# Half of the scaled one-hot rows of a gate phase made by ScalarE instead of VectorE

## The diff under test

ScalarE makes the scaled one-hot rows of the last 4 tokens of each group of 8; VectorE keeps those of the first 4. ScalarE has no comparison here: it takes the distance of the column number from the index, abs(column - index), and then relu(gate - gate x distance), which is the gate at distance 0 and zero elsewhere. The negated indices and gates are copied once in each layer. ScalarE makes the rows of group g + 1 ahead of its copies of group g. TensorE waits for either engine's rows by a semaphore of its own. The pool of semaphores of this stage grows from 57 to 60.

```diff
+        ACT_GT = 4
+        SELN, GATEN = SSF[:, 3 * DENSE:4 * DENSE], MACCf[:, 2176:2176 + DENSE]
+        FAR = MACCf[:, 2560:2560 + ACT_GT * P].rearrange("p (r n) -> p r n", r=ACT_GT)
...
                         for j in range(GT):
-                            pe.wait_ge(s["onehot"], GT * g + j + 1)
+                            if j < GT - ACT_GT:
+                                pe.wait_ge(s["onehot"], (GT - ACT_GT) * g + j + 1)
+                            else:
+                                pe.wait_ge(s["onehot_act"], ACT_GT * g + j - (GT - ACT_GT) + 1)
...
+                    act.wait_ge(s["selt"], 1)
+                    nc.scalar.activation(SELN, SELT[:, 0, :], ACT.Copy, scale=-1.0)
+                    nc.scalar.activation(GATEN, SELT[:, 2, :], ACT.Copy, scale=-1.0).then_inc(s["negated"], 1)
+                    act.wait_ge(s["negated"], 1)
+
+                    def act_onehots(g):
+
+                        if g >= 2:
+                            act.wait_ge(s["g_done"], g - 1)
+                        act.wait_ge(s["onehot_act"], ACT_GT * g)
+                        first = g * GT + GT - ACT_GT
+                        for j in range(ACT_GT):
+                            nc.scalar.activation(FAR[:, j, :], IOTA, ACT.Abs, bias=SELN[:, first + j:first + j + 1])\
+                                .then_inc(s["onehot_far"], 1)
+                        for j in range(ACT_GT):
+                            tok = first + j
+                            act.wait_ge(s["onehot_far"], ACT_GT * g + j + 1)
+                            nc.scalar.activation(OHB[g % 2][:, GT - ACT_GT + j, :], FAR[:, j, :], ACT.Relu,
+                                                 bias=SELT[:, 2, tok:tok + 1], scale=GATEN[:, tok:tok + 1])\
+                                .then_inc(s["onehot_act"], 1)
+
+                    act_onehots(0)
                     for g in range(GROUPS):
+                        if g + 1 < GROUPS:
+                            act_onehots(g + 1)
                         c, at = divmod(g * GT, GC32)
...
                         nc.vector.tensor_tensor(OHA[:, r:r + GT, :], bl(SELT[:, 1, tok:tok + GT], P), bc(IOTA, GT), ALU.is_equal)
-                        for j in range(GT):
+                        for j in range(GT - ACT_GT):
                             nc.vector.tensor_scalar(OHB[g % 2][:, j, :], IOTA, SELT[:, 0, tok + j:tok + j + 1],
                                                     SELT[:, 2, tok + j:tok + j + 1], ALU.is_equal, ALU.mult)\
                                 .then_inc(s["onehot"], 1)
```

More of the change, by code:

```diff
@@ L211, in build @@
         pools = [[ctx.enter_context(nc.semaphore(f"stage{n}_{k}")) for k in range(size)]
-                 for n, size in enumerate((57, 40, 40))]
+                 for n, size in enumerate((60, 40, 40))]
         assert all([x.num for x in pool] == list(range(pool[0].num, pool[0].num + len(pool))) for pool in pools)
@@ L1938, in stage_experts @@
                         " row_used started chain dots acted tick dif exp picked turned selt"
-                        " onehot g_done g_used g_saved g_stored0 g_stored1 g_back0 g_back1 gated loads")
+                        " onehot onehot_far onehot_act negated g_done g_used g_saved g_stored0 g_stored1 g_back0 g_back1 gated loads")
             tables = [I["peer_u"].rearrange("l e d -> (l e) d"), I["peer_v"].rearrange("l e d -> (l e) d")]
```

## The program it belongs to

```python
def block(hx):                                   # 128 tokens
    ...
    best_s, pos = lax.top_k(cand_s, PEER_TOPK)
    idx = jnp.take_along_axis(cand_i, pos, axis=-1)      # first index * 128 + second index
    gate = jax.nn.softmax(best_s, axis=-1)
    act = jax.nn.gelu(jnp.einsum('thkd,td->thk', exp_u[idx], hx).astype(F32), approximate=False)
    return jnp.einsum('thk,thkd->td', (gate * act).astype(hx.dtype), exp_v[idx])
```

## Where the time went without the edit

| | before |
|---|---|
| time, median of 3 | 4849.85 us (4847.77 to 4850.95) |
| profiled execution, own time | 4844.33 us |
| its span in the trace | 4842.5 us |
| TensorE matmul busy | 4115.0 us (85%) |
| VectorE busy | 2865.8 us (59%) |
| ScalarE busy | 1511.8 us (31%) |
| granted TensorE clock, mean | 0.934 |

### Profiler output for the unedited kernel

How to read it: one execution, slowest core, us unless ns; L and a number is a source line. 1 busy time by engine, 2 the same in 40 slices (tenths; PEclk the granted TensorE clock), 3 DMA queues, 4 the chain that set the end, 5 groups by cost and what they waited for, 6 DMA issues and landing times. The chain is left out here.

```text
span 4842.5 us, 62927 instructions
## 1 busy us (share of the span) xinstructions
PE 4115.0 (85%) x20824; PEld 3449.0 (71%) x20824; DVE 2865.8 (59%) x5634; ACT 1511.8 (31%) x2994; POOL 1772.6 (37%) x1392
## 2 busy tenths in 40 slices
PE   6888788788879959999878887887888799599998
PEld 4566577677668857888645765776776788588886
DVE  4113458455258996678942134584552589966788
ACT  4333433232331112224443344332323311122244
POOL 2244154343432403344432542543334324034443
PEclk8999998899989999999989999988999899999999
DMA  5333231000326928999753332210003279199997
GB/s 190 114 114 114 96 106 62 5 5 1 135 83 249 341 90 303 360 360 363 294 176 109 131 106 100 96 60 5 5 1 135 89 269 337 71 333 355 356 370 281
DMA packets 335074, 819.38 MB, mean 169 GB/s; under 512 B 29548, under 2 KB 109500, under 8 KB 332732
## 3 DMA queue, kind: packets, MB, share of 16 engines
q1 hardware_dynamic: 258772, 530.74, 31.0%
q0 software_dynamic: 73728, 268.47, 14.8%
q10 hardware_dynamic: 2304, 16.78, 0.8%
HBM read 791.15 MB, written 24.74 MB: 168 GB/s over the span
## 5 line engine op out<-in xcount | busy, mean ns | idle before, releaser
L298 POOL TENSOR_TENSOR weight_ring_low<-weight_ring,weights_high 128x512 fp32r<-128x512 f32 x608 | 825.2, 1364 | 1325.4 <-ACT weights_high L270 1324.7
L2033 PE MATMUL bank<-work,weight_ring 128*128 128x256 f32 x4096 | 905.1, 379 | 1.6 <-ACT gates_z L2130 1.6
L2033 PEld LDWEIGHTS bank<-work,weight_ring 128*128 128x128 f32 x4096 | 777.9, 190 | 110.5 <-issue 1.9
L270 ACT ACTIVATE weights_high<-weight_ring 128x512 fp32r<-128x512 f32 x672 | 414.5, 630 | 794.2 <-PE bank L323 539.0
L1448 PE MATMUL bank<-weight_ring 128*128 128x128 f32 x2880 | 393.6, 294 | 54.7 <-ACT weight_ring L1535 23.6
L322 PE MATMUL bank<-weights_high,h_features_high 128*128 128x512 f32 x960 | 387.7, 404 | 57.2 <-POOL weight_ring_low L298 35.5
L1448 PEld LDWEIGHTS bank<-weight_ring 128*128 128x128 f32 x2880 | 367.9, 206 | 91.9 <-ACT weight_ring L1531 36.1
L2049 PE MATMUL bank<-expert_low,expert_gates_split 128*128 128x512 f32 x1024 | 401.4, 392 | 0.0
L323 PE MATMUL bank<-weights_high,h_features_low 128*128 128x512 f32 x960 | 382.5, 398 | 0.0
L326 PE MATMUL bank<-weight_ring_low,h_features_high 128*128 128x512 f32 x960 | 382.0, 398 | 0.0
L1421 POOL TENSOR_TENSOR weight_ring<-weight_ring,layer_tables 128x512 f32<-128x512 f32 x168 | 215.2, 1300 | 377.6 <-DVEq L1644 202.2
(11 more groups left out here) (397 smaller groups left out, 8165.9 us busy)
## 6 DMA issues: line engine op xcount, KB each, us to landing
weight_ring<-in_peer_u_columns_dram SPq DMA_DIRECT2D x256, 512.0 KB, 6.2
weight_ring<-in_peer_v_dram SPq DMA_DIRECT2D x256, 512.0 KB, 5.9
weight_ring<-in_w_in_dram SPq DMA_DIRECT2D x208, 512.0 KB, 5.4
weight_ring<-in_w_mod_dram SPq DMA_DIRECT2D x32, 1024.0 KB, 5.2
weight_ring<-in_w_branch_dram SPq DMA_DIRECT2D x48, 512.0 KB, 6.9
weight_ring<-in_w_mod_dram SPq DMA_DIRECT2D x32, 512.0 KB, 6.6
weight_ring<-in_peer_wq_dram SPq DMA_DIRECT2D x32, 512.0 KB, 5.5
merged<-gate_matrix_rest SPq DMA_DIRECT2D x32, 512.0 KB, 8.8
```

What stands on the lines that cost most here:

```text
L270: nc.scalar.activation(WH[:, k % HIGHS, :], RW[:, j, k, :], ACT.Copy).then_inc(s["high"], 1)
L298: ops.tensor_tensor(RWL[:, j, k, :], RW[:, j, k, :], WH[:, k % HIGHS, :].bitcast(F32), ALU.subtract)\
L2033: mm = nc.tensor.matmul(PS[4 + p % 2][:, b * DENSE:(b + 1) * DENSE], UR[:, q % RB, k * P:(k + 1) * P], HTF[:, k, :], start=(k == 0), stop= ...
```

## Forecast, written ahead of the run

VectorE bounds the gate phase, then ScalarE: 64 x (3.85 - 3.15) - 2, about 43 us saved, giving 4806 us. Range: low end 4782 us with VectorE the limit again; high end second activations at 0.40 us each, no time given.

## Measured

The edit saved 0.64% of the run time.

| | before | after |
|---|---|---|
| time, median | 4849.86 us (4847.77 to 4850.95) | 4818.77 us (4814.45 to 4821.46) |
| ratio to before, 95% interval | | 0.9936 [0.9918, 0.9953] |
| profiled execution, own time | 4844.33 us | 4814.45 us |
| its span in the trace | 4842.5 us | 4812.6 us |
| gate phase, first and second layer | 123.7 and 123.6 us | 109.4 and 109.4 us |

The change makes the kernel 31 us faster (by the interval 23 to 40 us). A gate phase is taken here from the start of its first wide comparison on VectorE to the end of the last copy on ScalarE; the two phases are 14.2 us shorter each, 28.4 us together, and the spans of the profiled executions differ by 29.9 us.

A forecast was written before the change was run, and what follows sets the result against it.

The forecast's parts named there:

- VectorE bounds the phase: Gate phase before the change: VectorE's cycle of 3.85 us holds no idle time, over 64 cycles in two layers.
- Half of the scaled rows is about 1.07 us: VectorE in each group: four of eight scaled rows leave, half of 2.12 us, leaving a cycle of 2.78 us.
- ScalarE becomes the limit: Gate phase after the change: ScalarE's cycle of 3.1 us before allowances exceeds VectorE's 2.78 us.
- the hand-over from VectorE through TensorE and back: Gate phase: rival for the three-row run, this loop sets the cycle; 4835 us, no chance given.
- ScalarE's cycle is 3.15 us: ScalarE in each group: eight activations about 2.4 us, copies 0.72 us, and 0.05 us allowed for the second activations.
- an allowance of 0.05 us: ScalarE in each cycle: allowed for the second activations' two operands for each partition and semaphore wait, which no row prices.
- high end: Slow end of the forecast range: ScalarE's second activations at 0.40 us each; no total time given.
- The copies were counted at their length, 0.72 us: ScalarE in each group: the copies add 0.72 us to about 2.4 us of activations.
- Loads of tables as the way to be slower: ScalarE in each group: two table loads of 1.28 us, cycle 5.7 us, time about 4970 us; chance 5%.
- What is saved in the phase is saved at the end: Gate phase to kernel end: its saving, about 43 us, carries through to the kernel's time.
- the ring of expert weights: Gate phase: this ring can fill early, given as the reason that the phase's saving reaches the end.

## Looking back

### Why the prediction was right in its mechanism and too high in the gain

The main cause of the outcome: in the gate phase VectorE was the limit, at 3.85 us for a group of eight tokens; half of its scaled rows taken away leaves it 2.82 us of work, but the same rows on ScalarE, with its copies and stores, cost 3.39 us, so ScalarE became the limit. Of 1.03 us taken from VectorE in each group, 0.46 us is saved once the phase has settled. The last group's wide comparison starts 102.5 us after the first in place of 118.7, 16.2 us earlier; from there to the end of the phase it takes 7.0 us in place of 5.0, which leaves 14.2 us for each phase. The two phases are 28.4 us shorter, the kernel 31 us faster (23 to 40 us), where about 43 us were forecast (4849.85 less 43 is 4807; 4806 was written).

- *VectorE bounds the phase.* Right: it was busy for 123.26 of 123.70 us, and with the four rows taken away and made by nobody the kernel took 4786.98 beside 4846.31 us.
- *Half of the scaled rows is about 1.07 us.* Right but for a little: without ScalarE's rows a group took 2.82 us, 1.03 us less, not 2.78.
- *ScalarE becomes the limit.* Right: ScalarE is busy for 105.55 of 109.50 us and has no waits in an ordinary cycle. With one row given back to VectorE a group took 3.08 us, VectorE ran without waits and ScalarE waited for it 0.34 us; the time was 4801.64 us. If the hand-over from VectorE through TensorE and back had been the limit, more work on VectorE could not have helped.
- *ScalarE's cycle is 3.15 us.* This term was mis-sized: 3.39 us. Four distances take 1.17 us where 1.2 us were estimated. Four scaled rows take 1.54 us where 1.2 us and an allowance of 0.05 us stood: they carry two operands for each partition, the gate and the negated gate, and the activations that served as the price carry one. With the scale made a constant, and the semaphore waits kept, they fell from 0.48 to 0.39 us each and a group from 3.39 to 3.02 us. The Trainium skill, page "ScalarE: Activation LUTs", section "What ACT_TABLE_LOAD costs", says that each such pointer operand adds about 93 ns to an activation; the traces agree, with 0.09 us. The forecast had this case, second activations at 0.40 us each, as its high end; they start about 0.385 us apart.
- The copies were counted at their length, 0.72 us; the time from their start to the next activation's is 0.53 us, since successive activations overlap (copies from 1753.23 to 1753.87, the next activation from 1753.76). That was 0.19 us too much, and by luck hid part of the error above.
- *What the estimate left out:* ScalarE also starts a store to HBM once in four groups. It first waits for its own copies and then takes 0.34 us to start the transfer, which made that cycle 3.83 us in place of 3.24, 0.15 us for each group on average. As long as ScalarE had 3 us to spare in each group this cost nothing: before, groups with a store took 3.85 us like the others. With the stores started by SyncE every cycle was 3.24 us once the phase had settled, and the phase 4.0 us shorter. In the sum: 3.17 (2.4 + 0.72 + 0.05, rounded to 3.15 in the forecast) - 0.03 for the distances + 0.29 for the rows - 0.19 for the copies + 0.15 for the store = 3.39, as measured.
- *Loads of tables as the way to be slower.* None is in the gate phase: its 322 ScalarE instructions are all activations. The Trainium skill, page "ScalarE: Activation LUTs", section "Table sets: the hidden batching unit", says that cheap functions, relu, copy and abs among them, are in every set; the trace agrees, with copies, distances and rows changing places without a load.
- *What is saved in the phase is saved at the end.* Right within what the times resolve: in each of the five kernels the time fell with the two phases, by 31 us for 28 us with the change, by 35, 45 and 47 us for 37, 48 and 52 us with the stores started by SyncE, three rows and the constant scale, and by 59 us for 64 us where ScalarE made no rows. How early the ring of expert weights fills in the phase, which the forecast gave as its reason, was not looked into.

### What to carry to other kernels

When work moves from the engine that is the limit to one with time to spare, write down the receiving engine's whole cycle first, everything that it issues in order, with transfers that it starts and waits for its own results; what was free in its idle time is now on the path. Then size the share that moves so that the two cycles meet: here three rows of eight (3.08 us) beat four (3.39 us). Where the moved work can be written with fewer operands for each partition, as the constant scale here (3.02 us with four rows), that may be worth as much as the choice of the share. Four rows with the constant scale and the stores started by SyncE were not run together; by the cycles above, an estimate is 2.87 us for ScalarE, just above VectorE's 2.82.

### What the runs showed of the hardware that was not expected

A 128x128 activation took 0.39 us with one operand for each partition and 0.48 us with two, and successive ones started 0.29 and about 0.385 us apart; a semaphore wait on a result of the same engine, made four instructions earlier, added nothing visible. Starting a transfer from ScalarE behind its own copies held it up for 0.58 us beyond the ordinary step between copies and next activation (1.11 in place of 0.53 us), though the start itself shows as 0.34 us.
